# Hybrid decoder layer on one core: another order of PSUM banks for x's transposes, and a query unit and a key unit moved ahead of the meta rows

## What was changed

Two things change. The ring of banks for x's transposes begins with banks 2 and 0, where it had them in the last and the third last place. And in the schedule the split of chunk 2 comes before the first units, unit (1, 1) before the meta rows' transposes, unit (2, 0) directly behind these, and unit (2, 1) ahead of z1. The number of instructions is the same.

```diff
-    s = [("xin",), ("prep", 0), ("xT",), ("prep", 1), ("xm", 0)]
-    s += [("unit", 0, 0), ("unit", 1, 0), ("xm", 1), ("prep", 2), ("unit", 1, 1), ("unit", 0, "m"), ("gates", 0)]
-    s += [("prep", 3), ("unit", 2, 0), ("gates", 1), ("z",), ("unit", 2, 1), ("unit", 2, "m")]
+    s = [("xin",), ("prep", 0), ("xT",), ("prep", 1), ("xm", 0), ("prep", 2)]
+    s += [("unit", 0, 0), ("unit", 1, 0), ("unit", 1, 1), ("xm", 1), ("unit", 2, 0), ("unit", 0, "m"), ("gates", 0)]
+    s += [("prep", 3), ("unit", 2, 1), ("gates", 1), ("z",), ("unit", 2, "m")]
...
-                      {"x": [3, 4, 5, 6, 7, 0, 1, 2], "unit": [0, 1, 2], "S": [3, 4], "T": [5, 6], "O": [7]})
+                      {"x": [2, 0, 3, 4, 5, 6, 7, 1], "unit": [0, 1, 2], "S": [3, 4], "T": [5, 6], "O": [7]})
```

## The program it belongs to

```python
xn = rms_norm(h, norm1_w)                  # h: 16 meta rows, then 512 rows of x
proj = xn @ w_in                           # 1024 x 4368 columns
qa, ka, va, qg, kg, vg, rg, gdown, gate_a, gate_g = parts(proj)
gk = log_sigmoid(gdown @ gla_gate_up + gla_gate_bias) / 16      # decay gates
b = cumsum(gk)                             # within chunks of 64 rows
o = gla(qg * exp(b - mid), kg * exp(mid - b), vg, exp(b_last - b))
# then window attention with sinks, merge of both branches, w_out, and 32 experts
```

## Baseline

| what | value |
|---|---|
| median of 3 runs | 673.12 us (672.25 to 673.14) |
| the profiled execution, its own time | 672.45 us |
| its span in the trace | 670.6 us |
| PE busy | 651.4 us, 97% of the span |
| DVE busy | 391.0 us, 58% |
| ACT busy | 216.0 us, 32% |
| mean granted clock of PE | 0.997 |

### Profiler output for the unedited kernel

How to read it: one execution, slowest core, us unless ns; L and a number is a source line. 1 busy time by engine, 2 the same in 40 slices (tenths; PEclk the granted TensorE clock), 3 DMA queues, 4 the chain that set the end, 5 groups by cost and what they waited for, 6 DMA issues and landing times.

```text
span 670.6 us, 11228 instructions
## 1 busy us (share of the span) xinstructions
PE 651.4 (97%) x4481; PEld 504.6 (75%) x4481; DVE 391.0 (58%) x736; ACT 216.0 (32%) x448; POOL 101.5 (15%) x138
## 2 busy tenths in 40 slices
PE   5799999999999999999989999999999999999998
PEld 3579999988888888888789997575757565656565
DVE  4648335678897878786674667453443535261615
ACT  6346232234434444422435565302020201110112
POOL 3300015899300000000000010110110101010010
PEclk9899999999999999999999999999999999999999
DMA  7431123202231111212345056999999999999943
GB/s 243 146 125 65 64 65 107 83 1 64 88 101 65 64 64 55 72 48 79 126 175 234 33 227 276 388 407 412 401 420 396 422 395 419 402 417 406 417 186 126
DMA packets 49798, 138.78 MB, mean 207 GB/s; under 512 B 6202, under 2 KB 28235, under 8 KB 41556
## 3 DMA queue, kind: packets, MB, share of 16 engines
q1 hardware_dynamic: 47298, 134.37, 52.3%
q0 software_dynamic: 2304, 3.64, 1.5%
q10 hardware_dynamic: 146, 0.07, 0.0%
HBM read 138.62 MB, written 4.19 MB: 213 GB/s over the span
## 4 chain that ended last, share of the span: by engine, by line
PE 88%; DVE 6%; ACT 3%; issue 2%; DMA 1%; POOL 0%; ACTq 0%; DVEq 0%
PE bank L990 17%; PE bank L608 12%; PE bank L609 12%; PE bank L610 12%; PE bank L1003 8%; PE bank L1113 8%; PE bank L850 1%; DVE y_lo L1902 1%; PE bank L1014 1%; PE bank L877 1%; PE bank L874 1%; ACT whi L1232 1%; DVE sig_a L1616 1%; DVE sig_a L1612 1%; DMA wraw<-in_w_out 1%
## 5 line engine op out<-in xcount | busy, mean ns | idle before, releaser
L1546 DVE TENSOR_TENSOR wlo<-wraw,whi 128x2048 fp32r<-128x2048 f32 (+1 forms) x25 | 56.4, 2258 | 20.3 <-ACT whi L1232 20.3
L608 PE MATMUL bank<-whi,xhi 128*128 128x256 f32 x224 | 64.4, 288 | 0.0
L609 PE MATMUL bank<-wlo,xhi 128*128 128x256 f32 x224 | 63.0, 281 | 0.0
L610 PE MATMUL bank<-whi,xlo 128*128 128x256 f32 x224 | 62.9, 281 | 0.0
L608 PE MATMUL bank<-xhi,whi 128*128 128x512 f32 x152 | 61.4, 404 | 0.0
L609 PE MATMUL bank<-xlo,whi 128*128 128x512 f32 x152 | 60.1, 395 | 0.0
L610 PE MATMUL bank<-xhi,wlo 128*128 128x512 f32 x152 | 59.7, 393 | 0.0
L990 PE MATMUL bank<-wgate,xgT 128*64 128x256 f32 x512 | 58.4, 381 | 0.7 <-ACT xgT L1424 0.7
L990 PE MATMUL bank<-wup,xgT 128*64 128x256 f32 x512 | 58.4, 381 | 0.0
L1003 PE MATMUL bank<-wdown,hT 128*64 128x512 f32 x256 | 58.1, 595 | 0.0
L1879 DVE SCALAR_TENSOR_TENSOR hg<-bank,pair_w,hs 128x256 f32<-128x256 f32 x16 | 7.7, 484 | 81.1 <-ACT hs L1451 81.1
(11 more groups left out here) (333 smaller groups left out, 1356.3 us busy)
## 6 DMA issues: line engine op xcount, KB each, us to landing
wgate<-in_expert_w_gate SPq DMA_DIRECT2D x32, 1024.0 KB
wup<-in_expert_w_up SPq DMA_DIRECT2D x32, 1024.0 KB
wdown<-in_expert_w_down SPq DMA_DIRECT2D x32, 1024.0 KB, 17.4
wraw<-in_w_in SPq DMA_DIRECT2D x17, 1024.0 KB, 5.3
wraw<-in_w_out SPq DMA_DIRECT2D x4, 1024.0 KB, 5.4
h<-in_x SPq DMA_DIRECT2D x4, 512.0 KB, 4.8
wraw<-in_w_gla_branch SPq DMA_DIRECT2D x2, 1024.0 KB, 4.9
wraw<-in_w_attn_branch SPq DMA_DIRECT2D x2, 1024.0 KB, 5.0
```

The lines of the kernel that those rows point to most:

```text
L608: nc.tensor.matmul(ps, lhi(k), rhi(k), start=(k == 0), stop=False)
L609: nc.tensor.matmul(ps, lhi(k), rlo(k), start=False, stop=False)
L610: last = nc.tensor.matmul(ps, llo(k), rhi(k), start=False, stop=(k == kt - 1))
L1546: nc.vector.tensor_tensor(wl, raw, wh.bitcast(F32), ALU.subtract).then_inc(s_lo, 1)
```

## Forecast, written ahead of the run

PE, busy 651.4 of 670.6 us, was taken as the bound. Terms -3.10 - 1.50 (first passes) + 4.37 (new wait) + 1.50 (clock behind it) = +1.27 us; stated 673.9 us, range 671.9 to 675.9.

## Timing with the edit

Run time stayed within half a per cent, up by 0.15%.

The changed kernel takes 673.25 us in the median of 20 runs (672.64 to 674.55), the kernel before 672.19 us in 20 runs beside them: a ratio of 1.0015, with a 95% interval of 1.001 to 1.0021, or 1.06 us slower. The profiled execution took 672.94 us (before: 672.45), its span is 671.1 us (670.6), 0.5 us longer.

What follows compares the result with a forecast made beforehand.

Steps and rivals of the forecast that it cites:

- Banks: Gate pass on PE takes the bank of the first transpose, so it begins at 17.38 us: 3.10 us gained.
- Clock in the first passes: First two passes on PE: with less idle time ahead, the clock no longer falls to 0.50; 1.50 us gained.
- The condition of the term: PE at the transposes of x: the clock must already be up at 17 us.
- the second rival: First passes, PE from 17.4 to 21 us, stay at 1.2 GHz too: +2.77 us, 675.2 us; chance 0.13.
- z1 later in spite of the gain: z1 on PE starts at 46.78 us instead of 45.60, as one unit of 5.78 us now precedes it.
- The chain behind z1: Step z on DVE, up to the addition into kgm that frees bank 1, ends 13.08 us after z1's start S.
- The new wait: PE waits at unit (3, 2) for bank 1 until 60.01 us: 4.37 us lost.
- Clock behind the wait: Chunk 3's tiles on PE: about 3 us at clock 0.50 after the new wait, costing 1.50 us.
- The base: Starting time the sum was added to: profiled execution 672.45 us, median of the runs shown 0.67 us above it.
- the third rival: Bank 1 is free when PE reaches unit (3, 2), so the whole gain stays: -4.60 us, 667.9 us; chance 0.14.

Runs made afterwards that it cites:

- the third experiment: The changed kernel with unit (2, 1) put back behind z1 and step z; 669.77 us median, ratio 0.997 against the kernel before.
- the filler: The changed kernel with 15 matmuls of 512 columns that nobody reads, put ahead of unit (3, 2) inside the new wait; 671.78 us median, ratio 0.9992 against the kernel before.

## Afterwards

### Why the prediction held, and where it did not

The forecast was +1.27 us, and +1.06 us was measured, by the mechanism that it named. That the two numbers are so close is partly luck: in the trace the start of unit (3, 2) moved by -0.64 us and not by -0.23, so that the forecast was 0.4 us too high at that point, and the medians differ by more than the two traces do. Each term against the trace of the changed kernel:

- **Banks**: the gate pass at 17.38 forecast, 17.35 measured. None of the later passes waited. The term of -3.10 us was -3.13. It took the end of the transposes as fixed, which it is not: in the trace of the banks alone the pass began at 18.17.
- **Clock in the first passes**: -1.50 forecast, and 31.42 - 26.64 - 3.13 = 1.65 measured. The stretch at 0.50 in the kernel before ran until 24.8 us and so 3.4 us, not the 3.20 of the row; the bound of 1.60 was too low. The filler in the kernel before shows the cause: idle time filled, clock up, 1.6 us faster with the gate pass starting where it did. The condition of the term held: in the changed kernel's trace the pace of the transposes doubled at 15.0 us, in the middle of them, and behind them the first passes ran at full pace, 1.85 us. The sentence of the Trainium skill that was weighed here ("TensorE: Matmul & The Clock Gate", "Part 4: PE-mode transpose", full clock not reached in transposes) is the one that stood beside the second rival. The trace does not agree with it for this kernel.
- **z1 later in spite of the gain**: 46.78 forecast, 46.46 measured.
- **The chain behind z1**: S + 13.08 forecast, S + 13.09 in the changed kernel, S + 13.08 in the one with the banks alone. It hangs on the moment when DVE takes z1 up, as the third experiment shows: there DVE took it up 2.27 us earlier, held back by chunk 3's low part until 44.03, and the release came 2.28 us earlier.
- **The new wait**: 4.37 us forecast and 4.0 in the waits; PE resumed at 59.60, where 60.01 was forecast. 0.32 of the 0.41 us are z1's, the rest is that PE follows a release of DVE after 0.05 us, and not after the 0.15 that I took from the gate pass.
- **Clock behind the wait**: +1.50 forecast from a row with 512 columns, 1.47 measured with 256; the filler gave 1.5. It was the term with the least behind it. The stretch came sooner than I had said, from 59.3 to 62.7 us and not from about 61 to 64.
- **The base**: the stated 673.9 us was 0.65 too high, mostly since it leaned on a median of three runs 0.67 us above the profiled execution. Over 20 runs the median lies 0.26 below it.

One sentence was too easy. I gave ACT's decay exponentials 2 us and more of cover because they move with PE. That held only because PE itself was held up: with bank 1 released early they became the next wait, 1.1 us. It did not enter the sum, but the price of the third rival, the whole 4.6 us kept, was too good for this schedule; it was to be had only with z1 where it was, in the kernel with the banks alone.

### What to carry to other kernels

- When work is put ahead of the head of a long chain on other engines, count PE's work between the head and the first instruction that needs the chain's end, before and after. Here 14.64 us of work covered a chain of 13.08; taking 5.78 us of work away made a wait of 4 us out of a slack that no view of waits had shown.
- A ring of banks ties uses that have nothing to do with each other: bank 1's release stood at the end of a chain of log terms only because of the order of two steps on DVE. Ask of each bank who frees it, and what stands ahead of that instruction.
- Try the halves of a change apart. The change is 1.06 us slower; its one-line half, the ring of banks, is 4.65 us faster than the kernel before (667.63 us) and the best version found here.

### What the runs showed of the hardware that I had not expected

- **The clock fell without idle time.** Behind about 3 us in which PE ran only matmuls of 16 columns or of 17 rows of contraction, back to back, the granted clock was 0.50 from 42.0 to 45.2 us, in both traces of the same kernel; with 0.93 us of full matmuls ahead of z0 it stayed at 1.00 in the traced execution and in two more of six. Where the same small matmuls stood apart, with a full unit between z0 and z1, no fall was seen.
- **Filling an idle time of PE with useless matmuls made the kernel faster**, by 1.5 and 1.6 us, and in both they ended before the wait did. In the traces, idle times of 0.7 to 1.1 us (ahead of the gate pass, for `kgm`, for `vg`) left the clock at 1.00, and with those of 3.3, 3.9 and twice 4.0 us came a stretch of 3.4 us at 0.50, which began between 0.6 us before the end of the idle time and 1 us after it.
- **An execution's mean clock sorts its time.** Of the 40 executions of the kernel before that were taken beside the experiments, the one at 1.00 took 670.73 us, 26 at 0.997 took 671.76 to 672.53, and 13 at 0.995 took 672.70 to 673.79. What brought the clock down further in the last group is not known; none of them has a trace.
- **The pace of the transposes of x doubled in the middle of them**, and not at the same point: from 0.21 to 0.11 us each at 14.6 us in the kernel before, at 15.0 in the changed one, at 16.8 with the banks alone, and between 14.3 and 16.6 in the other traces. In the trace of the kernel before and in that of the changed one, the first record of the granted clock, 1.00, stands at that moment; the windows show 1.00 ahead of it as well, so there the pace tells more than they do. The later this happens, the later the gate pass can start: 17.35 us in the one, 18.17 in the other.
- **Two small operations of POOL became slower beside a larger one of DVE.** The two multiplications into `tabm` took 1.04 us together in the kernel before and 3.24 us in the changed one, where DVE's subtraction of 2048 columns now runs at the same time (26.5 to 28.8 us). The other traces agree: 3.09 to 3.24 us in the six in which that subtraction overlaps them, 1.04 us in the four in which it does not. One of these four is the kernel with four full matmuls ahead of z0, where the two engines have the same order as in the changed kernel and only the weights landed later, so that the subtraction began at 27.39 us, behind them. Nobody waited for them.
